# A hybrid encoder layer on eight cores: the SSM input bias moved from TensorE to GpSimd, more constant products, side work moved behind x

## The chip, the cores and the metric

The kernel runs on the eight cores of one Trainium2 chip. Each core computes 128 of the 1024 tokens of one layer, with all weights, and reads what it needs from HBM; the cores don't talk to each other. The metric is the device time of the slowest core in microseconds, the median of several runs. The profile is of one execution; times below are microseconds from the start of the core's span, on core 4, the slowest, where no other core is named.

Five engines matter: TensorE (PE; PEld is its weight load), VectorE (DVE), ScalarE (ACT), GpSimd (POOL) and the queues that issue transfers (SPq, ACTq, POOLq).

## The reference, cut to what matters

One layer: a token mixer of three branches (forgetting attention, a diagonal state space model (SSM), chunked attention), cross-attention, and a gated MLP with a short convolution. The change touches only the start of the mixer, where the inputs of the branches are projected from x:

```python
z = x @ w_in + b_in
fq, fk, fv, ff, su, cq, ck, cv, g_fox, g_ssm, g_ca = jnp.split(z, np.cumsum(_SPLITS)[:-1], axis=-1)
...
# in _s5, su is uf: each group of 16 channels drives 64 complex states
xr = jnp.einsum('bsgc,gpc->bsgp', ug, bbr)
xi = jnp.einsum('bsgc,gpc->bsgp', ug, bbi)
_, _, hr, hi = lax.associative_scan(_complex_linear_combine, (a_r, a_i, xr, xi), axis=1)
```

A core needs the SSM state at its first token, and so su, bias included, for all tokens before its own. For tokens that lie before the sequence's start (the first cores have fewer tokens before their own) the bias must not be added; a row of flags, valid_u, says where it counts.

## The kernel before, in words

Products with full float32 accuracy are done as three products: each operand is split into a high half (a copy in the type fp32r, by ScalarE) and a low half (the rest, by VectorE), and TensorE computes high·high, high·low and low·high. The halves of x are XH and XL, those of the weights WH and WL. Weights come in slots of 1 MB (two pieces, each a quarter of a ring of four); x comes in eight tiles of 128 channels, each with its piece of weight slot 0.

The start of the program, in TensorE's order:

- 12 products of constants (line 546), while nothing has arrived.
- The x part (`pe_first`, line 551): for each of the eight tiles of x the three products for seven blocks of prior tokens. A block is 128 tokens by 256 SSM channels in one PSUM bank; the first half of the channels. Before tile k, ScalarE makes its high halves (1368, 1369), VectorE its low halves (1730, 1733).
- The bias of these seven blocks, as two products each (`pe_su_bias`, line 538): the row of flags (VROWR) times the high and the low half of the bias row (SUBH, SUBL). The rows lie in partition 32 of tiles that GpSimd has cleared (1250).
- The forget logits (562), the SSM inputs of the core's own tokens (575), seven more blocks of prior tokens from weight slot 1 (592, each with its bias pair 538), eight transposes of the B matrices (1539).
- The keys of the forgetting attention, from weight slots 2 and 3, four blocks each (600). Before the first block of a slot TensorE waits for the slot's low halves (`wait_lo`). Behind the first block of the second key slot it turns a table of powers (1551), behind later ones it computes the start state from UTOK (634).

ScalarE copies each finished block from PSUM to UTOK (613). VectorE's order is a written one too: low halves of x, low halves of slot 1 (441), forget logits from PSUM (1754), powers of the state rates by doubling (`doubled`, 1704 to 1725), the B matrices (1782 to 1789), cumulative sums of the forget gates (`forget_sums`, 1818 to 1824), low halves of the first key slot (441), phases (1802 to 1807), low halves of the second key slot (441), the table (1813, 1814). Parts of it are small steps on 128x16 numbers, each waiting for the one before: `rates_in`, `angles`, `half_angles`, `first_step`, `doubled(1)` stand between the tiles of x. GpSimd sets up constants, issues eleven small loads once x has come so far (1271), stores the cumulative sums (1275), and is then idle until the scan.

SyncE's queue loads x and the slots; the load of slot 1 is issued when tile 5 of x has landed.

Of the kernel before, what the change touches and what calls it, by code (L numbers as in the profile page):

```python
# [18 lines left out]
F32 = mybir.dt.float32  # L19
F32R = mybir.dt.float32r  # L20
BF16 = mybir.dt.bfloat16
ALU = mybir.AluOpType
# [229 lines left out]
def hybrid_layer(nc, xT, x_own, memT, w_slots, w_ff, b_ff, b_cols, su_bias, valid_u, valid_k, fox_halo_mask,  # L252
                 ca_mask, ca_halo_mask, halo_on, g_row, b_row, back_count, lam_re, lam_im, log_dt, b_re, b_im, c_re, c_im,
                 ssm_d, rel, rel_halo, conv, ln_cols, cum_scratch, out):
    with ExitStack() as ctx:
# [41 lines left out]
        VROW, SUB = at("VROW", 203.25, PRIOR), at("SUB", 191.25, HALF)  # L297
        VROWR, SUBH, SUBL = at("VROWR", 161, PRIOR, F32R), at("SUBH", 193.25, HALF, F32R), at("SUBL", 164.5, HALF, F32R)
# [77 lines left out]


        params, wff_loaded, sub_loaded = sem("params_loaded"), sem("ff_weights_loaded"), sem("su_bias_loaded")
        sub_hi, sub_lo = sem("su_bias_hi"), sem("su_bias_lo")
# [4 lines left out]
        rates, bias_clear = sem("rates_loaded"), sem("bias_rows_cleared")  # L384
# [149 lines left out]
        def pe_su_bias(pe, j):  # L534

            _, _, a, b = BLOCKS[j]
            for part in (SUBH, SUBL):
                mm = pe.matmul(bank(block_bank(j))[:, 0:256], VROWR[:, P * b:P * b + P],
                               part[:, 256 * a:256 * a + 256], start=False, stop=(part is SUBL))
            mm.then_inc(blk_done, 1)  # L540

        def pe_first(pe):

            pe.wait_ge(wff_clear, 1)
            for _ in range(12):
                pe.matmul(bank(7)[:, 0:P], ONES[:, :], ONES[:, :], start=True, stop=True)
            for k in range(KD):
                for x_, w_, done in ((xh, wh, x_hi), (xh, wl, w0_lo), (xl, wh, x_lo)):
                    pe.wait_ge(done, k + 1)
                    for b in range(OUTER):  # L550
                        pe.matmul(bank(block_bank(b))[:, 0:256], x_[:, k, P * b:P * b + P], w0_slice(w_, k),
                                  start=(k == 0 and x_ is xh and w_ is wh), stop=False)
            pe.wait_ge(sub_hi, 2)
            pe.wait_ge(sub_lo, 1)
            for j in range(OUTER):
                pe_su_bias(pe, j)
            pe.wait_ge(wff_ready, 1)
            pe.wait_ge(xraw[KD - 1], 32)
            for k in range(KD):
                for c in range(S // FFT):  # L560
                    x0 = k * NX + K0 + FFT * c
                    mm = pe.matmul(bank(6)[FFM * c:FFM * c + FFM, 0:FFT], wf[:, k, :], XRAW[:, x0:x0 + FFT],
                                   start=(k == 0), stop=(k == KD - 1))
            mm.then_inc(ff_done, 1)
# [14 lines left out]
        def pe_block(pe, j):  # L579
            s, kind, a, b = BLOCKS[j]  # L580
            if j == (U1 if s == 1 else FIRST[s]):
                for q in (2 * s, 2 * s + 1):
                    wait_lo(pe, q)
            pe.wait_ge(blk_free, bank_before(j) + 1)
            dst = bank(block_bank(j))
            for k in range(KD):
                q, kk = 2 * s + k // 4, k % 4
                if kind in ("u", "fv", "cv"):
                    p0 = {"u": P * b, "fv": K0 + P * b, "cv": CA0 + (64 + P * (b - 1) if b else 0)}[kind]
                    w = slice(kk * 256, kk * 256 + 256)  # L590
                    for x_, w_ in ((xh, wh), (xh, wl), (xl, wh)):
                        mm = pe.matmul(dst[:, 0:256], x_[:, k, p0:p0 + P], w_(q)[:, w],  # L592
                                       start=(k == 0 and x_ is xh and w_ is wh),
                                       stop=(k == KD - 1 and x_ is xl and kind != "u"))
                else:
                    p0, n = {"fk": (K0 + HALF * b, HALF),
                             "ck": (CA0 + CK_CHUNK * b, CK_CHUNK)}[kind]
                    w = slice(kk * 256 + a % 2 * P, kk * 256 + a % 2 * P + P)
                    for i, (w_, x_) in enumerate(((wh, xh), (wh, xl), (wl, xh))):
                        mm = pe.matmul(dst[:, 0:n], w_(q)[:, w], x_[:, k, p0:p0 + n],  # L600
                                       start=(k == 0 and i == 0), stop=(k == KD - 1 and i == 2))
            if kind == "u":
                pe_su_bias(pe, j)
            else:
                mm.then_inc(blk_done, 1)

        def act_block(act, j):
            s, kind, a, b = BLOCKS[j]
# [15 lines left out]
        def pe_prior(pe, t):  # L624

            pe.wait_ge(tj_copied, TABLE_GROUPS)
            if t >= 2:
                pe.wait_ge(g_used, t - 1)
            pe.wait_ge(blk_free, SU_BLOCKS)
            for c in range(2):  # L630
                for g in range(2):
                    j0 = (2 * t + c) * P + 64 * g
                    c0 = 32 * t + 16 * g
                    mm = pe.matmul(bank(4 + t % 2)[64 * g:64 * g + 64, c * 16 * NPB:(c + 1) * 16 * NPB],  # L634
                                   TJ[:, j0:j0 + 64], utok[:, :, c0:c0 + 16], start=True, stop=True)
            mm.then_inc(g_done, 1)
# [609 lines left out]
        def _(pool):  # L1246
            pool.memset(ONES[:, :], 1.0 / D)
            pool.memset(WF[:, :], 0.0).then_inc(wff_clear, 1)
            for rows_ in (VROWR, SUBH, SUBL):
                pool.memset(rows_[:, :].bitcast(F32), 0.0).then_inc(bias_clear, 1)  # L1250
            pool.memset(IDN[:, :], 0.0)
            pool.memset(IDB[:, :], 0.0)
            pool.memset(CMB[:, :], 0.0)
# [101 lines left out]

        @block.scalar
        def _(act):
            act.dma_start(WFF[:, :], w_ff).then_inc(wff_loaded, 16)
            for dst, src in ((SP[:, 0:16], lam_re), (SP[:, 16:32], lam_im), (SP[:, 32:48], log_dt)):
                act.dma_start(dst, src).then_inc(rates, 16)  # L1360
            act.dma_start(VROW[32:33, :], valid_u).then_inc(sub_loaded, 16)
            act.dma_start(SUB[32:33, :], su_bias).then_inc(sub_loaded, 16)
            act.wait_ge(wff_loaded, 16)
            act.wait_ge(wff_clear, 1)
            act.activation(wf[:, :, 0:8], v3(WFF, KD, 8), ACT.Copy).then_inc(wff_ready, 1)
            for k in range(KD):
                act.wait_ge(xraw[k], 32)
                act.activation(w0_slice(wh, k), w0_slice(raw_piece, k), ACT.Copy).then_inc(w0_hi, 1)
                act.activation(xh[:, k, :], XRAW[:, k * NX:(k + 1) * NX], ACT.Copy).then_inc(x_hi, 1)
                if k == 0:  # L1370
                    act.wait_ge(rates, 48)
                    act.activation(spv(4), spv(2), ACT.Exp).then_inc(sa, 1)
                elif k == 1:
# [7 lines left out]
            act.wait_ge(sub_loaded, 32)  # L1381
            act.wait_ge(bias_clear, 3)
# [272 lines left out]
        def _(dve):  # L1655
# [72 lines left out]
            for k in range(KD):  # L1728
# [6 lines left out]
                if k == 0:  # L1735
# [9 lines left out]
            dve.wait_ge(sub_hi, 1)  # L1745
            dve.wait_ge(bias_clear, 3)
            TT(SUBL[32:33, :], SUB[32:33, :], SUBH[32:33, :].bitcast(F32), ALU.subtract).then_inc(sub_lo, 1)
# [363 lines left out]
```

## Time and profile before

| | |
|---|---|
| median of 3 runs | 612.67 us (612.5 to 613.63) |
| span of the profiled execution, slowest core (4) | 610.5 us, 2.2 below the median |
| spans of the other cores | 607.4 to 609.3 us (core 2: 609.3) |
| TensorE busy | 592.5 us, 97% of the span |
| VectorE, ScalarE, GpSimd busy | 326.8, 202.2, 92.9 us |
| chain that ended last | TensorE 91%, VectorE 3%, transfers 2%, ScalarE 2% |

The page's map of the span, in 40 slices of 15.3 us, each digit the busy share in tenths:

```profile
PE   6999999999999999999999999999999999999994
DVE  3789992465767664124641535440513174446894
ACT  3728314212122211233552634331424042113670
POOL 3300000000044466302320620000101010000000
PEclk7999999999999999999999999999999999999998
```

TensorE is busy in every slice but the first and the last, at full granted clock but in the first and the last. VectorE is full in slices 4 to 6, 46 to 92 us, behind the stretch that the change edits.

### The profile page before, as it was taken

How to read it: one execution, taken by the hardware profiler on the slowest of the kernel's cores; microseconds unless marked ns; L12 is line 12 of the kernel's file. 1: busy time of each engine (PE TensorE's matmuls, PEld its weight loads, DVE VectorE, ACT ScalarE, POOL GpSimd, SP SyncE). 2: the span in 40 equal slices, each digit the busy share in tenths (PEclk: the TensorE clock that was granted, in tenths of full speed). 3: DMA queues.
4: the chain of work that ended last, by engine and by line, in shares of the span. 5: the costliest groups of instructions: out<-in, count | busy, mean ns of one | idle time of the engine just before them, and what ended most of it. 6: DMA issues, size and time to landing. Idle time of an engine off the chain costs nothing.

```text
span 610.5 us, 11896 instructions; the slowest of 8 cores (607.4 to 610.5 us)
## 1 busy us (share of the span) xinstructions
PE 592.5 (97%) x4963; PEld 558.1 (91%) x4963; DVE 326.8 (54%) x892; ACT 202.2 (33%) x406; POOL 92.9 (15%) x160
## 2 busy tenths in 40 slices
PE   6999999999999999999999999999999999999994
PEld 6989887799999999987888989999999999999994
DVE  3789992465767664124641535440513174446894
ACT  3728314212122211233552634331424042113670
POOL 3300000000044466302320620000101010000000
PEclk7999999999999999999999999999999999999998
DMA  7812213010110223699995855999484988999201
GB/s 215 248 56 88 71 31 107 1 70 3 70 52 19 105 74 143 166 301 324 319 355 180 288 200 162 304 341 358 156 280 159 298 290 281 285 305 297 76 1 34
DMA packets 19610, 108.56 MB, mean 178 GB/s; under 512 B 3346, under 2 KB 4914, under 8 KB 8420
## 3 DMA queue, kind: packets, MB, share of 16 engines
q1 hardware_dynamic: 15408, 97.01, 47.8%
q0 software_dynamic: 3568, 10.73, 6.3%
q8 instruction: 39, 0.64, 0.4%
q10 hardware_dynamic: 580, 0.06, 0.1%
q14 instruction: 15, 0.12, 0.1%
HBM read 107.23 MB, written 0.56 MB: 177 GB/s over the span
## 4 chain that ended last, share of the span: by engine, by line
PE 91%; DVE 3%; DMA 2%; ACT 2%; SPq 1%; issue 1%; DVEq 0%
PE PS L516 32%; PE PS L592 17%; PE PS L600 13%; PE PS L1615 8%; PE PS L1133 5%; PE PS L787 2%; PE PS L801 2%; DMA RAW<-in_w_slots 2%; PE PS L634 1%; PE PS L849 1%; PE PS L575 1%; PE PS L531 1%; PE PS L671 1%; PE PS L684 1%; PE PS L853 1%; PE PS L1092 1%
## 5 line engine op out<-in xcount | busy, mean ns | idle before, releaser
L516 PE MATMUL PS<-XF,RAW 128*128 128x130 f32 (+1 forms) x768 | 86.3, 275 | 0.0
L516 PEld LDWEIGHTS PS<-XF,RAW 128*128 128x128 f32 x768 | 86.0, 191 | 0.2 <-issue 0.2
L592 PE MATMUL PS<-WH,XH 128*128 128x256 f32 x280 | 80.3, 287 | 0.0
L592 PE MATMUL PS<-WL,XH 128*128 128x256 f32 x280 | 78.6, 281 | 0.0
L592 PE MATMUL PS<-WH,XL 128*128 128x256 f32 x280 | 78.5, 281 | 0.0
L516 PE MATMUL PS<-XRES,RAW 128*128 128x130 f32 x512 | 60.0, 276 | 0.0
L516 PEld LDWEIGHTS PS<-XRES,RAW 128*128 128x128 f32 x512 | 58.3, 190 | 1.2 <-issue 1.0
L592 PEld LDWEIGHTS PS<-WH,XH 128*128 128x128 f32 x280 | 52.7, 188 | 2.3 <-ACT VC L613 0.4
L592 PEld LDWEIGHTS PS<-WL,XH 128*128 128x128 f32 x280 | 52.8, 188 | 0.0
L592 PEld LDWEIGHTS PS<-WH,XL 128*128 128x128 f32 x280 | 52.7, 188 | 0.0
L600 PE MATMUL PS<-XH,WH 128*128 128x512 f32 (+1 forms) x128 | 46.6, 364 | 0.0
L600 PE MATMUL PS<-XH,WL 128*128 128x512 f32 (+1 forms) x128 | 46.0, 360 | 0.0
L600 PE MATMUL PS<-XL,WH 128*128 128x512 f32 (+1 forms) x128 | 46.0, 359 | 0.0
L895 DVE CUSTOM_DVE_ANT_0 SB<-PS,MB 128x1024 f32<-128x1024 f32 (+1 forms) x16 | 16.4, 1025 | 32.6 <-PE PS L787 17.2
L495 DVE TENSOR_TENSOR WKL<-RAW,WKH 128x1024 fp32r<-128x1024 f32 x16 | 18.9, 1221 | 17.5 <-ACT WKH L488 17.5
L600 PEld LDWEIGHTS PS<-XH,WH 128*128 128x128 f32 x128 | 24.1, 188 | 3.3
L600 PEld LDWEIGHTS PS<-XH,WL 128*128 128x128 f32 x128 | 24.1, 188 | 2.8
L600 PEld LDWEIGHTS PS<-XL,WH 128*128 128x128 f32 x128 | 24.1, 188 | 2.7
L735 POOL TENSOR_TENSOR YG<-T 128x130 f32<-128x130 f32 x16 | 7.7, 480 | 122.7 <-DVE T L700 122.6
L1171 DVE TENSOR_TENSOR WDL<-RAW,WDH 128x1024 fp32r<-128x1024 f32 (+1 forms) x24 | 25.8, 1129 | 0.0
L1512 ACT ACTIVATE GL<-CV 128x128 f32<-128x128 f32 x22 | 6.8, 310 | 56.8 <-DVE CV L1991 56.8
L1133 PE MATMUL PS<-WDH,HPH 128*128 128x256 f32 x88 | 25.0, 284 | 0.0
(378 smaller groups left out, 1252.9 us busy)
## 6 DMA issues: line engine op xcount, KB each, us to landing
RAW<-in_w_slots SPq DMA_DIRECT2D x87, 1024.0 KB, 6.7
XRAW<-in_xT SPq DMA_DIRECT2D x8, 513.0 KB, 8.4
MB<-cum_scratch POOLq DMA_DIRECT2D x8, 512.0 KB, 15.7
MB<-in_rel POOLq DMA_DIRECT2D x8, 320.0 KB, 5.6
RAW<-in_w_slots SPq DMA_DIRECT2D x8, 128.0 KB, 10.7
MRAW<-in_memT POOLq DMA_DIRECT2D x1, 1024.0 KB, 16.2
XRES<-in_x_own POOLq DMA_DIRECT2D x1, 520.0 KB, 4.7
GROW<-in_g_row POOLq DMA_DIRECT2D x1, 512.0 KB, 9.6
```

The source lines that it names most:

```text
L495: dve.tensor_tensor(WKL[HOME[n]][:, c], RAWS[HOME[n]][:, c], WKH[i % 2][:, c].bitcast(F32), ALU.subtract).then_inc(mem_lo, 1)
L516: mm = pe.matmul(dst[:, f, t], w[:, c0:c0 + P], x[:, k, t], start=(k == 0), stop=(k == nk - 1))
L592: mm = pe.matmul(dst[:, 0:256], x_[:, k, p0:p0 + P], w_(q)[:, w], start=(k == 0 and x_ is xh and w_ is wh), stop=(k == KD - 1 and x_ is xl ...
L600: mm = pe.matmul(dst[:, 0:n], w_(q)[:, w], x_[:, k, p0:p0 + n], start=(k == 0 and i == 0), stop=(k == KD - 1 and i == 2))
L735: pool.tensor_tensor(YG[:, g:g + OWN], t4(0), t4(1), ALU.add).then_inc(yadd, 1)
L787: mm = pe.matmul(PS[:, c0:c0 + w], q[r, p, HALO:OWN], keys[r, p, k0 + c:k0 + c + w], start=True, stop=(kind != "fox" or not last))
L801: mm = pe.transpose(turn_bank(u, g)[:, i * P:(i + 1) * P], src[:, col:col + P], IDN[:, :])
L895: dve.tensor_tensor_reduce(prob_tile(u)[:, 0:n], PS[:, c0:c0 + n], bias, 1.0, LOWEST, ALU.add, ALU.max, MX[:, b:b + 1]).then_inc(s_sum, 1)
L1133: mm = pe.matmul(dst, hp_tile(x, k), w, start=(k == 0 and i == 0), stop=(k == FF_TILES - 1 and i == 2))
L1171: dve.tensor_tensor(WDL[HOME[q // 2]][:, c0:c0 + w], raw_piece(q)[:, 0:w], WDH[d % WD_RING][:, 0:w].bitcast(F32), ALU.subtract).then_inc(w ...
L1512: act.activation(GL[:, i % 2 * QN:(i % 2 + 1) * QN], CV[:, i % 2 * QN:(i % 2 + 1) * QN], ACT.Gelu_apprx_tanh).then_inc(gelu_done, 1)
L1615: mm = pe.matmul(dst[:, f, :], a, b, start=(k == 0 and t == 0), stop=(k == KD - 1 and t == 2))
```

## The change

- The bias products are gone, with their rows, halves and waits. In their place GpSimd loads the bias broadcast to all partitions (SUBB) and the flags as columns (VCOL, one number per token of a block), and for each of the 14 blocks multiplies 256 bias numbers by the block's flag (into SUBM) and adds them to the block in UTOK once ScalarE has copied it. The first seven additions stand ahead of GpSimd's load of VK8, the other seven behind its store of the cumulative sums. The state products wait for all 14.
- 28 constant products instead of 12.
- ScalarE: the load of the forget weights (WFF) and their copy move from ahead of x to behind the rates and behind x; the row conversions go. The wait for the rates moves from behind tile 0 to behind tile 1.
- VectorE: `rates_in` moves from behind tile 0 to behind tile 1; `first_step` and `doubled(1)` move from between tiles 5, 6 and 7 to behind the low halves of slot 1.

```diff
-            for rows_ in (VROWR, SUBH, SUBL):
-                pool.memset(rows_[:, :].bitcast(F32), 0.0).then_inc(bias_clear, 1)
...
+            pool.dma_start(SUBB[:, :], su_bias.partition_broadcast(P)).then_inc(sub_loaded, 16)
+            with nc.allow_non_contiguous_dma("a column of flags per block of tokens"):
+                pool.dma_start(VCOL[:, :], valid_u.rearrange("o (n p) -> p (o n)", p=P)).then_inc(sub_loaded, 16)
+
+            def bias_inputs(a):
+
+                for j, (_, kind, half, b) in enumerate(BLOCKS):
+                    if kind == "u" and half == a:
+                        c = slice(256 * a, 256 * a + 256)
+                        n = NPB * a + b
+                        tmp = SUBM[:, n % 2 * 256:n % 2 * 256 + 256]
+                        if n >= 2:
+                            pool.wait_ge(u_biased, n - 1)
+                        pool.tensor_scalar(tmp, SUBB[:, c], VCOL[:, b:b + 1], None,
+                                           ALU.mult).then_inc(masked_bias, 1)
+                        pool.wait_ge(masked_bias, n + 1)
+                        pool.wait_ge(blk_free, j + 1)
+                        pool.tensor_tensor(utok[:, b, c], tmp, utok[:, b, c], ALU.add).then_inc(u_biased, 1)
+
+            pool.wait_ge(sub_loaded, 32)
+            bias_inputs(0)
             pool.wait_ge(blk_done, U1)
             pool.dma_start(VK8[0:8, :], valid_k).then_inc(vk_loaded, 16)
             pool.wait_ge(cum_ready, 1)
             pool.dma_start(cum_scratch, FFE[0:8, :]).then_inc(cum_out, 16)
+            bias_inputs(1)
...
-            for _ in range(12):
+            for _ in range(28):
                 pe.matmul(bank(7)[:, 0:P], ONES[:, :], ONES[:, :], start=True, stop=True)
...
-            pe.wait_ge(sub_hi, 2)
-            pe.wait_ge(sub_lo, 1)
-            for j in range(OUTER):
-                pe_su_bias(pe, j)
...
-            if kind == "u":
-                pe_su_bias(pe, j)
-            else:
-                mm.then_inc(blk_done, 1)
+            mm.then_inc(blk_done, 1)
...
-            pe.wait_ge(blk_free, SU_BLOCKS)
+            pe.wait_ge(u_biased, 2 * NPB)
...
-            act.activation(SUBH[32:33, :], SUB[32:33, :], ACT.Copy).then_inc(sub_hi, 1)
-            act.activation(VROWR[32:33, :], VROW[32:33, :], ACT.Copy).then_inc(sub_hi, 1)
+            act.wait_ge(wff_loaded, 16)
+            act.wait_ge(wff_clear, 1)
+            act.activation(wf[:, :, 0:8], v3(WFF, KD, 8), ACT.Copy).then_inc(wff_ready, 1)
...
-                elif k == 5:
-                    first_step()
-                elif k == 6:
-                    doubled(1)
...
             for q in range(2, RING):
                 split_lo(dve, q)
-            doubled(2)
+            first_step()
+            for m in range(1, 3):
+                doubled(m)
```

GpSimd's order before, from the last small loads to the scan (DMA is the issue of a transfer; YG<-T is the first addition of the scan):

```order
L1271 DMA CONV<-in_conv 128x88
L1271 DMA LNC<-in_ln_cols 128x32
L1273 DMA VK_93<-in_valid_k 8x1024
L1275 DMA cum_scratch<-FFE 8x1024
L735 TENSOR_TENSOR YG<-T_101 128x130
```

And now, from the last added load to the second pair behind the store of the sums:

```order
L1259 DMA VCOL<-in_valid_u 128x7x1
L1270 TENSOR_SCALAR SUBM<-SUBB,VCOL 128x256
L1274 TENSOR_TENSOR UTOK<-SUBM,UTOK 128x256
...
L1274 TENSOR_TENSOR UTOK<-SUBM,UTOK 128x256
L1279 DMA VK_93<-in_valid_k 8x1024
L1281 DMA cum_scratch<-FFE 8x1024
L1270 TENSOR_SCALAR SUBM<-SUBB,VCOL 128x256
L1274 TENSOR_TENSOR UTOK<-SUBM,UTOK 128x256
L1270 TENSOR_SCALAR SUBM<-SUBB,VCOL 128x256
L1274 TENSOR_TENSOR UTOK<-SUBM,UTOK 128x256
```

Where nothing stood, seven pairs stand ahead of the load of VK8 and seven behind the store of the sums.

VectorE's order before, around the sixth tile of x (XL and WL are low halves, SP and PRM the tiles of the small steps):

```order
L1733 TENSOR_TENSOR XL<-XRAW,XH 128x1026
L1714 TENSOR_TENSOR SP<-SP 128x16
L1715 TENSOR_SCALAR PRM<-SP 128x16
L1716 SCALAR_TENSOR_TENSOR PRM<-SP 128x16
L1704 TENSOR_TENSOR SP<-PRM 128x16
L1705 TENSOR_TENSOR SP<-PRM 128x16
L1706 TENSOR_TENSOR SP<-SP 128x16
L1707 TENSOR_SCALAR SP<-SP 128x16
L1708 TENSOR_TENSOR PRM<-PRM,SP 128x16
L1709 TENSOR_TENSOR PRM<-PRM,SP 128x16
L1730 TENSOR_TENSOR WL<-RAW_106,WH 128x256
```

And now, from the sixth tile's low half to the small steps:

```order
L1734 TENSOR_TENSOR XL<-XRAW,XH 128x1026
L1731 TENSOR_TENSOR WL<-RAW_104,WH 128x256
L1734 TENSOR_TENSOR XL<-XRAW,XH 128x1026
L1731 TENSOR_TENSOR WL<-RAW_104,WH 128x256
L1734 TENSOR_TENSOR XL<-XRAW,XH 128x1026
L440 TENSOR_TENSOR WL<-RAW_105,WH 128x1024 x2
L1715 TENSOR_TENSOR SP<-SP 128x16
L1716 TENSOR_SCALAR PRM<-SP 128x16
L1717 SCALAR_TENSOR_TENSOR PRM<-SP 128x16
L1705 TENSOR_TENSOR SP<-PRM 128x16
```

The nine steps of `first_step` (and the ten of `doubled(1)`) have moved from between the tiles to behind the two low halves of slot 1.

## Rows read from the trace of the kernel before

**Rows 1.** Chain of waits in order of time, 0 to 200 us: start, us, engine, line.

```profile
31.95 1.10 PE PS L551 x7
33.05 1.67 PE PS L538 x14
34.72 3.59 PE PS L562 x64
...
48.50 0.24 PE PS L538 x2
...
68.13 27.93 PE PS L600 x120
```

**Rows 2.** Timeline of TensorE around x: start, us, line, operation, count, idle time before.

```profile
1.25 4.48 PE L546 MATMUL PS<-ONES 128*128 128x128 f32 x24 [1.25 <-POOL WF L1248]
9.97 1.86 PE L551 MATMUL PS<-WH,XH 128*128 128x256 f32 x7 [4.24 <-ACT XH L1369]
...
24.57 1.00 PE L551 MATMUL PS<-WH,XH 128*128 128x256 f32 x7
...
27.07 0.99 PE L551 MATMUL PS<-WH,XH 128*128 128x256 f32 x7
```

**Rows 3.** Busy time by stretch, all engines; the 0.50 is TensorE's granted clock.

```profile
7.91:14.74 6.83, 4.77 (x22) 4.77 (x23) 4.09 (x9) 4.41 (x9) 0.00 (x0) 0.50 0.95 314
```

**Rows 4.** Timeline of ScalarE: x tile 5, slot 1, last block of first key slot.

```profile
23.12 1.04 ACT L1369 ACTIVATE XH<-XRAW 128x1026 fp32r<-128x1026 f32 x1
...
29.18 2.01 ACT L437 ACTIVATE WH<-RAW 128x1024 fp32r<-128x1024 f32 x2 [0.91 <-DMA RAW<-in_w_slots]
...
90.50 0.69 ACT L620 ACTIVATE KTF<-PS,BC 128x512 f32<-128x512 f32 x1 [4.90 <-PE PS L600]
```

**Rows 5.** Timeline of VectorE: side work, logits, low halves of both key slots.

```profile
25.34 0.17 DVE L1714 TENSOR_TENSOR SP<-SP 128x16 f32<-128x16 f32 x1
...
27.18 0.42 DVE L1730 TENSOR_TENSOR WL<-RAW,WH 128x256 fp32r<-128x256 f32 x1
...
34.91 0.18 DVE L1722 TENSOR_TENSOR SP<-PRM 128x16 f32<-128x16 f32 x1
...
36.37 0.18 DVE L1709 TENSOR_TENSOR PRM<-PRM,SP 128x16 f32<-128x16 f32 x1
38.43 2.00 DVE L1754 TENSOR_SCALAR FFB<-PS,DC 8x256 f32<-8x256 f32 x4 [1.89 <-issue]
...
63.21 2.34 DVE L441 TENSOR_TENSOR WL<-RAW,WH 128x1024 fp32r<-128x1024 f32 x2
...
86.30 2.36 DVE L441 TENSOR_TENSOR WL<-RAW,WH 128x1024 fp32r<-128x1024 f32 x2
```

**Rows 6.** Timeline of VectorE at two places where GpSimd adds.

```profile
195.29 2.75 DVE L441 TENSOR_TENSOR WL<-RAW,WH 128x1024 fp32r<-128x1024 f32 x2
...
297.88 0.29 DVE L1894 SCALAR_TENSOR_TENSOR TG<-TG,PS 128x130 f32<-128x130 f32 x1 [2.92 <-ACT TG L1448]
298.21 1.22 DVE L1896 SCALAR_TENSOR_TENSOR GATES<-GATES,TG 128x130 f32<-128x130 f32 x1
```

**Rows 7.** Timeline of GpSimd: a clearing of 256 columns, and the same two places.

```profile
0.88 0.32 POOL L1248 MEMSET WF<- 128x256 f32 x1
...
195.19 0.42 POOL L743 TENSOR_TENSOR HH<-P 128x130 f32<-128x130 f32 x1 [0.84 <-DVE P L720]
195.56 1.40 POOL L744 TENSOR_TENSOR HH<-P 128x130 f32<-128x130 f32 x1
...
297.88 1.40 POOL L1335 TENSOR_TENSOR MBH<-MBH,CAMH 128x576 f32<-128x576 f32 x1 [5.76 <-DMA MBH<-in_rel_halo]
```

**Rows 8.** Line 1896 alone: count, ns shortest/median/longest, first and last start.

```profile
L1896 DVE SCALAR_TENSOR_TENSOR GATES<-GATES,TG x8: 294/295/1217, 293.6 to 317.4; 128x130 f32<-128x130 f32 x8
```

**Rows 9.** Timeline of TensorE on core 2: the turned tables.

```profile
94.52 1.91 PE L1551 MATMUL PS<-IDN,TT 128*128 128x128 f32 x16
```

**Rows 10.** Timeline of ScalarE on core 2: slot 1.

```profile
29.08 2.01 ACT L437 ACTIVATE WH<-RAW 128x1024 fp32r<-128x1024 f32 x2 [1.73 <-DMA RAW<-in_w_slots]
```

More of the change, by code:

```diff
@@ L296, in hybrid_layer @@
         VK8 = at("VK8", 120.5, S)
-        VROW, SUB = at("VROW", 203.25, PRIOR), at("SUB", 191.25, HALF)
-        VROWR, SUBH, SUBL = at("VROWR", 161, PRIOR, F32R), at("SUBH", 193.25, HALF, F32R), at("SUBL", 164.5, HALF, F32R)
+        SUBB, VCOL, SUBM = at("SUBB", 161, HALF), at("VCOL", 163, NPB), at("SUBM", 163.125, HALF)
         BACKN = at("BACKN", 167, P)
@@ L378, in hybrid_layer @@
         params, wff_loaded, sub_loaded = sem("params_loaded"), sem("ff_weights_loaded"), sem("su_bias_loaded")
-        sub_hi, sub_lo = sem("su_bias_hi"), sem("su_bias_lo")
+        masked_bias, u_biased = sem("su_bias_masked"), sem("prior_inputs_biased")
         xraw = [sem(f"x_loaded{k}") for k in range(KD)]
@@ L383, in hybrid_layer @@
         w0_hi, w0_lo, w_hi, w_lo = sem("w_first_hi"), sem("w_first_lo"), sem("w_hi"), sem("w_lo")
-        rates, bias_clear = sem("rates_loaded"), sem("bias_rows_cleared")
+        rates = sem("rates_loaded")
         pair_done, pr_act, pr_dve = sem("pair_done"), sem("pair_emptied_by_act"), sem("pair_emptied_by_dve")
@@ L532, in pe_unscaled_pair @@
             mm.then_inc(pair_done, 1)
[L534 to L539, printed above, removed]
-            mm.then_inc(blk_done, 1)
         def pe_first(pe):
             pe.wait_ge(wff_clear, 1)
-            for _ in range(12):
+            for _ in range(28):
                 pe.matmul(bank(7)[:, 0:P], ONES[:, :], ONES[:, :], start=True, stop=True)
@@ L550, in pe_first @@
                     for b in range(OUTER):
-                        pe.matmul(bank(block_bank(b))[:, 0:256], x_[:, k, P * b:P * b + P], w0_slice(w_, k),
-                                  start=(k == 0 and x_ is xh and w_ is wh), stop=False)
-            pe.wait_ge(sub_hi, 2)
-            pe.wait_ge(sub_lo, 1)
-            for j in range(OUTER):
-                pe_su_bias(pe, j)
+                        last = k == KD - 1 and x_ is xl
+                        mm = pe.matmul(bank(block_bank(b))[:, 0:256], x_[:, k, P * b:P * b + P], w0_slice(w_, k),
+                                       start=(k == 0 and x_ is xh and w_ is wh), stop=last)
+                        if last:
+                            mm.then_inc(blk_done, 1)
             pe.wait_ge(wff_ready, 1)
@@ L593, in pe_block @@
                                        start=(k == 0 and x_ is xh and w_ is wh),
-                                       stop=(k == KD - 1 and x_ is xl and kind != "u"))
+                                       stop=(k == KD - 1 and x_ is xl))
                 else:
@@ L601, in pe_block @@
                                        start=(k == 0 and i == 0), stop=(k == KD - 1 and i == 2))
-            if kind == "u":
-                pe_su_bias(pe, j)
-            else:
-                mm.then_inc(blk_done, 1)
+            mm.then_inc(blk_done, 1)
         def act_block(act, j):
@@ L1357, in _ @@
         def _(act):
-            act.dma_start(WFF[:, :], w_ff).then_inc(wff_loaded, 16)
             for dst, src in ((SP[:, 0:16], lam_re), (SP[:, 16:32], lam_im), (SP[:, 32:48], log_dt)):
                 act.dma_start(dst, src).then_inc(rates, 16)
[L1361 to L1365, printed above, removed]
             for k in range(KD):
@@ L1369, in _ @@
                 act.activation(xh[:, k, :], XRAW[:, k * NX:(k + 1) * NX], ACT.Copy).then_inc(x_hi, 1)
-                if k == 0:
+                if k == 1:
                     act.wait_ge(rates, 48)
                     act.activation(spv(4), spv(2), ACT.Exp).then_inc(sa, 1)
-                elif k == 1:
+                    act.dma_start(WFF[:, :], w_ff).then_inc(wff_loaded, 16)
+                elif k == 2:
                     act.wait_ge(su, EXP_STEP)
@@ L1380, in _ @@
                     act.activation(spv(12), spv(10), ACT.Sin).then_inc(sa, 1)
-            act.wait_ge(sub_loaded, 32)
-            act.wait_ge(bias_clear, 3)
-            act.activation(SUBH[32:33, :], SUB[32:33, :], ACT.Copy).then_inc(sub_hi, 1)
-            act.activation(VROWR[32:33, :], VROW[32:33, :], ACT.Copy).then_inc(sub_hi, 1)
+            act.wait_ge(wff_loaded, 16)
+            act.wait_ge(wff_clear, 1)
+            act.activation(wf[:, :, 0:8], v3(WFF, KD, 8), ACT.Copy).then_inc(wff_ready, 1)
             for q in range(2, RING):
@@ L1734, in _ @@
                    ALU.subtract).then_inc(x_lo, 1)
-                if k == 0:
+                if k == 1:
                     rates_in()
@@ L1740, in _ @@
                     half_angles()
-                elif k == 5:
-                    first_step()
-                elif k == 6:
-                    doubled(1)
-            dve.wait_ge(sub_hi, 1)
-            dve.wait_ge(bias_clear, 3)
-            TT(SUBL[32:33, :], SUB[32:33, :], SUBH[32:33, :].bitcast(F32), ALU.subtract).then_inc(sub_lo, 1)
             for q in range(2, RING):
                 split_lo(dve, q)
-            doubled(2)
+            first_step()
+            for m in range(1, 3):
+                doubled(m)
             dve.wait_ge(ff_done, 1)
```

## The prediction, made before the changed kernel was timed

> **What bounds the kernel now.** I read four views, in this order. The chain of waits, in order of time, says that TensorE sets the end nearly everywhere: after its first products (31.95 us) it runs through products with x, bias products, forget logits, own inputs, inputs again and the keys without a hole [rows 1]. So a piece taken from TensorE early is worth its length, as long as the operands of the next piece are there. The timeline of TensorE shows the one long hole, 4.24 us ahead of x, and the clock table what came of it: half clock (1.2 GHz) from 7.91 to 14.74 us [rows 2, 3]. The timelines of ScalarE and VectorE say how late the operands are. VectorE is the one to look at: from 38.43 us it works without a hole worth naming to the low halves of the second key slot, which start at 86.30 us and end at 88.66 [rows 5]; TensorE starts the products that need them at 90.3 us, where the last of the four blocks before is ready to copy [rows 4]. That is 1.6 us of slack. For the first key slot it is 68.13 us against 65.55, 2.6 us of slack [rows 1, 5]. **TensorE is the bound, but VectorE follows it by less than the change wants to save.**
>
> **The change part by part,** on core 4, the profiled and slowest one. Its span of 610.5 us stands against a median of 612.67; I keep the 2.2 us between them.
>
> TensorE. The 28 bias products go: 14 in 1.67 us, and 7 pairs of 0.24 us, 3.35 us in all [rows 1]. In the x part, the last high half of tile 5 is ready at 24.16 us (23.12 + 1.04) [rows 4]. A tile of x takes TensorE 2.50 us [rows 2], so with tiles 5, 6 and 7 behind it the part ends at 31.65 us instead of 33.05. This needs full clock from the start and VectorE's side work out of tiles 5 to 7; the 28 constant products give the first (12 of them took 4.5 us, so 28 reach to about 9 to 11 us, and x starts at 9.97), the moves give the second. From the forget logits to the keys TensorE needs 68.13 - 34.72 = 33.4 us, less 1.7 of pairs, 31.7. It reaches the keys at 63.4 us, 4.7 us earlier.
>
> VectorE. Between x and the forget logits stand now the low halves of slot 1 and then all three steps of side work: the first step (25.34 to 27.15 us) and two doublings of 1.64 us each (34.91 to 36.55), 5.1 us [rows 5]. The halves wait for slot 1, whose load the change does not touch: ScalarE starts on it at 29.18 us [rows 4], and two conversions and the last subtraction take 3.4 us. So the logits are read from 29.18 + 3.4 + 5.1 = 37.7 us, against 38.43: 0.7 us gained, not 4.7. From there VectorE needs 27.1 us to the low halves of the first key slot and 50.2 us to those of the second [rows 5]. If nothing else changed, TensorE would wait at 63.4 until 64.8 us, be at the second key slot at 64.8 + 22.2 = 87.0, and wait until 87.9. The net gain would be 90.3 - 87.9 = 2.4 us.
>
> GpSimd. It gets 14 pairs of operations of 128x256, a product by the flag and an addition, seven from about 34 us (when the blocks are copied) and seven behind the cumulative sums at 64 us. In time it hides them: it has nothing else to do, and the blocks are wanted by the state products only some 40 us later. What it does not hide is the port. Rows of this kernel show it: GATES<-GATES,TG, a VectorE operation with both inputs in SBUF, takes 295 ns in the median of eight, and 1.22 us when it starts at 298.21 in the middle of GpSimd's addition (297.88 to 299.28); the operation before it, beside the same addition but with an input in PSUM, takes its usual 0.29 us [rows 6 to 8]. And the other way round: GpSimd's addition at 195.56 takes 1.40 us instead of 0.42 beside two VectorE subtractions, and these take 2.75 us instead of 2.36 [rows 5 to 7]. They take turns, one whole operation each. Every step of VectorE's side work, its doublings, the steps of the B matrices and the phases have their inputs in SBUF; in this chain only the reading of the logits (2.0 us) has not.
>
> Price. An addition of 256 columns lies between 0.42 us for 130 and 1.40 us for 576 [rows 7], 0.69 us by the line through them. For the product by a flag I have no row; the nearest are the clearing of 256 columns, 0.32 us [rows 7], and the addition, 0.69; I take 0.45, as it has one input. VectorE's blocked operation went on 0.15 us before GpSimd's record ended (298.21 + 1.22 - 0.295 = 299.13 against 299.28), so a pair holds the port for 0.30 + 0.54 = 0.84 us, 14 pairs for 11.8 us. Off go about 0.1 us for each of the 28 operations (the gaps that VectorE has anyway between linked steps, and what GpSimd waits for it), and 1.2 us for the part of the first seven that runs beside the logits. Left are 7.8 us by which VectorE is late at the second key slot: 87.9 + 7.8 = 95.7 us, against 90.3 before, 5.4 us lost. Bounds: zero, if the additions fell into VectorE's waits or if small operations slipped through; and with 0.69 us for the product (1.08 us a pair, 15.1 us) 11 us.
>
> The Trainium skill's page SBUF — State Buffer, section "SBUF: two separate sides", says that the shared pair of ports is an exclusive lock, held for the full instruction by a GpSimd operation or by a VectorE operation with two SBUF inputs, whichever starts first. The trace agrees on the lock, but its rows give it back 0.15 us before the record's end; with the full 1.14 us a pair VectorE would be some 12 us late and the sum 4 us higher.
>
> Other cores. Core 2 has the second longest span; its second key slot began at 94.52 - 5.55 = 89.0 us (the turned tables stand behind its first block), and slot 1 is converted from 29.08 us [rows 9, 10]. The same sum gives 29.08 + 3.4 + 5.1 + 50.2 + 7.8 = 95.6, 6.6 us lost: 609.3 + 6.6 = 615.9, the same as core 4 (610.5 + 5.4).
>
> The clock. TensorE would wait about 4 us or more ahead of the first key slot and 3 ahead of the second. The one hole of 4.24 us in the trace was followed by 6.83 us at half clock, which costs 3.4 us [rows 2, 3]. A fall in the first is swallowed by the wait at the second; one behind the second is paid. It is not sure to come; between 0 and 3.4 us I take 1.7. **Forecast: 615.9 + 1.7 + 2.2 = 619.8 us.**
>
> The other edits. The constant products have a bound on the other side too: where x comes early they would hold it up by 1 to 2 us, which the wait at the keys swallows. Moved side work of ScalarE (0.26 us behind x in place of two row conversions) and one more wait for the rates, now behind tile 1, stand before tiles that arrive later; nothing. The added loads go out behind eleven others on GpSimd's queue, and nobody but the additions waits for them.
>
> **The rivals.**
> Not held: VectorE's steps of 16 columns slip through, or the additions run in its waits. Then the gain is the one of the chain without them: core 4 gains 2.4 us, core 2 1.2, both end at 608.1 us, 610.3 with what lies around, faster. For it speaks that the blocked operations in the rows were larger (130 and 1024 columns), against it that the row with 130 columns waited for its whole rest. It decides at one point: whether the first doublings after 34 us keep their pace of 1.64 us.
> Held in part: GpSimd's operations are shorter, or half of them meet logits, copies or waits. VectorE is 4 us late, core 2 at 609.3 - 1.2 + 4 = 612.1: 614.3 us.
> Held for more (product at 0.69 us, or the full hold of the page), with a fall of the clock: 619 + 3.4 + 2.2, about 624 us.
> All kept: the low halves are early enough and TensorE keeps its 4.7 us: 608.0. Against it stands the 1.6 us of slack.
>
> **How the numbers follow.** Forecast (616.5 to 622) 0.55; held in part 0.2, of which 0.05 so little that it ends within the measurement; held for more 0.07; not held 0.15; all kept 0.03. 0.2% is 1.2 us, about what a measurement of this kernel can tell from no change. Faster: 0.18; same: 0.05; slower: 0.77. The range leaves out the two fast cases and the far end: 612.5 to 624.
>
> **What would show it.** In the profile after: the doublings on VectorE between 34 and 46 us and the phases from 66 us are stretched from 1.64 us to 2.5 or more while GpSimd works, operations of 0.18 us show 0.4 to 0.7; GpSimd's additions show more than 0.69 us. TensorE waits for the low halves of both key slots, 5 us and 3 us, and the second begins near 95.7 us. The x part ends near 31.6 us at full clock, and there are no products on bias rows. It is wrong if the doublings keep their pace, if TensorE's waits at the key slots are below 2 us, or if the slot-1 load comes earlier and VectorE with it.

## The result: slower, 621.1 us against 612.6

| | before | after |
|---|---|---|
| median of the runs | 612.59 us (4 runs) | 621.12 us (619.81 to 621.48, 4 runs) |
| ratio of the times | | 1.0125, 95% interval 1.0107 to 1.0142 |
| span of core 4, the slowest | 610.5 us | 618.0 us |
| TensorE starts the second key slot, core 4 | 90.3 us | 96.4 us |
| TensorE waits for low halves of the key slots | 0 | 10.1 us |

Ratios are against runs of before on the same chip. On the chip of experiment 4 the records show a clock of 0.81 for stretches behind 240 us, and both kernels take some 19 us more; there only the ratio is to be read.

The page of the profile after. Its part 1, two rows of part 2, and the first line of the chain:

```profile
PE 594.3 (96%) x4967; PEld 559.3 (90%) x4967; DVE 334.7 (54%) x891; ACT 200.6 (32%) x404; POOL 118.9 (19%) x187
...
PE   9999597999999999999999999999999999999994
...
PEclk9999798999999999999999999999999999999998
...
PE 80%; DVE 12%; DMA 4%; ACT 1%; SPq 1%; issue 1%; DVEq 0%
```

TensorE has two dips that before did not have, in the fifth and seventh slice (62 to 77 us and 93 to 108 us), and the clock dips with them. VectorE now holds 12% of the chain, in before 3%. The table of TensorE's waits (us in total, times, the longest) names them:

```profile
PE PS L590 <- DVE WL L440: 10.1, 2, 6.7
PE PS L918 <- ACT SQ L977: 1.5, 1, 1.5
```

TensorE's timeline (start, us, engine, line, operation, and in brackets the idle time before it), from the constant products to the two key slots and the first turned table; the two rows behind it are before's second key slot and first turned table:

```profile
1.25 9.37 PE L537 MATMUL PS<-ONES 128*128 128x128 f32 x56 [1.25 <-POOL WF L1235]
10.37 1.07 PE L543 MATMUL PS<-WH,XH 128*128 128x256 f32 x7
...
29.47 0.98 PE L543 MATMUL PS<-WH,XL 128*128 128x256 f32 x7
30.38 3.66 PE L552 MATMUL PS<-XRAW,WF 128*32 128x256 f32 x64
...
68.98 0.77 PE L590 MATMUL PS<-XH,WH 128*128 128x512 f32 x1 [6.73 <-DVE WL L440]
...
96.40 0.77 PE L590 MATMUL PS<-XH,WH 128*128 128x512 f32 x1 [3.38 <-DVE WL L440]
...
103.43 0.82 PE L1552 MATMUL PS<-IDN,TT 128*128 128x128 f32 x6
```

```profile
90.30 0.40 PE L600 MATMUL PS<-XH,WH 128*128 128x512 f32 x1
...
95.90 1.91 PE L1551 MATMUL PS<-IDN,TT 128*128 128x128 f32 x16
```

The hole of [rows 2] ahead of x is gone and the x part ends at 30.4 us instead of 33.05. TensorE reaches the keys at 62.3 us (68.98 - 6.73) instead of 68.1, and stands still for 6.7 us; at the second slot for 3.4 us more. From the first turned table to the end it is 618.0 - 103.43 = 514.6 us, in before 610.5 - 95.90 = 514.6: all of the 7.5 us lies ahead of the tables. 6.1 us of it is the later start of the second slot, and 1.4 us its first block, which takes 7.0 instead of 5.6 us at half clock (1.2 GHz, granted from 96.0 to 99.4 us on this core).

Why VectorE is late stands in its timeline, against that of GpSimd (these rows answer to [rows 5] and [rows 7]). VectorE:

```profile
30.25 2.36 DVE L440 TENSOR_TENSOR WL<-RAW,WH 128x1024 fp32r<-128x1024 f32 x2 [3.65 <-ACT WH L436]
...
36.14 0.17 DVE L1708 TENSOR_SCALAR SP<-SP 128x16 f32<-128x16 f32 x1
36.35 0.73 DVE L1709 TENSOR_TENSOR PRM<-PRM,SP 128x16 f32<-128x16 f32 x1
36.99 0.17 DVE L1710 TENSOR_TENSOR PRM<-PRM,SP 128x16 f32<-128x16 f32 x1
37.20 0.34 DVE L1723 TENSOR_TENSOR SP<-PRM 128x16 f32<-128x16 f32 x1
37.46 0.18 DVE L1724 TENSOR_TENSOR SP<-PRM 128x16 f32<-128x16 f32 x1
...
40.59 2.00 DVE L1750 TENSOR_SCALAR FFB<-PS,DC 8x256 f32<-8x256 f32 x4
```

GpSimd:

```profile
36.30 0.73 POOL L1274 TENSOR_TENSOR UTOK<-SUBM,UTOK 128x256 f32<-128x256 f32 x1
37.01 0.94 POOL L1270 TENSOR_SCALAR SUBM<-SUBB,VCOL 128x256 f32<-128x256 f32 x1
```

A step of 16 columns that takes 0.19 us takes 0.73 us when it is issued behind the start of the addition at 36.30, and ends 0.05 us behind the addition's record, so it went on 0.14 us before that record's end. Beside the product, whose record is longer (0.94 us), one step takes 0.34 us and the next ones run freely. The four two-input steps that products catch in this stretch go on 0.31 to 0.36 us behind the product's start (here 37.20 + 0.34 - 0.18 = 37.36, behind 37.01), not near its end. The logits are read at 40.6 us, 2.9 us later than the sum without the pairs has it, and the low halves of the second key slot start at 93.94 us instead of 86.30.

### The profile page after: what moved, and what is told of

It reads as the page before. It is cut to its first block, busy times and chain, and to the rows that moved or that the text cites. A ratio compares the mean times of both kernels' runs of the same rounds, so it can differ in the third digit from the quotient of the medians.

```text
span 618.0 us, 11935 instructions; the slowest of 8 cores (615.4 to 618.0 us)
## 1 busy us (share of the span) xinstructions
PE 594.3 (96%) x4967; PEld 559.3 (90%) x4967; DVE 334.7 (54%) x891; ACT 200.6 (32%) x404; POOL 118.9 (19%) x187
## 4 chain that ended last, share of the span: by engine, by line
PE 80%; DVE 12%; DMA 4%; ACT 1%; SPq 1%; issue 1%; DVEq 0%
PE PS L515 32%; PE PS L582 13%; PE PS L590 9%; PE PS L1616 7%; PE PS L1120 5%; DMA RAW<-in_w_slots 3%; PE PS L774 2%; PE PS L788 2%; PE PS L621 1%; PE PS L836 1%; PE PS L530 1%; PE PS L658 1%; DVE WL L440 1%; PE PS L671 1%; DVE DBL L1801 1%
## 5 line engine op out<-in xcount | busy, mean ns | idle before, releaser
L590 PE MATMUL PS<-XH,WH 128*128 128x512 f32 (+1 forms) x128 | 48.1, 376 | 10.1 <-DVE WL L440 10.1
L882 DVE CUSTOM_DVE_ANT_0 SB<-PS,MB 128x1024 f32<-128x1024 f32 (+1 forms) x16 | 16.4, 1025 | 32.6 <-PE PS L774 17.2
```

The costliest lines, as they stand in the source:

```text
L882: dve.tensor_tensor_reduce(prob_tile(u)[:, 0:n], PS[:, c0:c0 + n], bias, 1.0, LOWEST, ALU.add, ALU.max, MX[:, b:b + 1]).then_inc(s_sum, 1)
```

## The experiments

**1. What the pairs cost, and which half of a pair.** Four kernels on one chip, the fourth in experiment 2. No pairs at all, and with the product or the addition alone; all three leave out the bias of the prior inputs. The edit for no pairs:

```diff
-            pe.wait_ge(u_biased, 2 * NPB)
+            pe.wait_ge(blk_free, SU_BLOCKS)
...
-            bias_inputs(0)
-            bias_inputs(1)
```

> The changed kernel without GpSimd's 14 pairs (the inputs of the prior block stay without their bias; the two added loads stay). Theory (the pairs' hold on VectorE is the whole loss): VectorE reads the logits at 37.7 us instead of 40.6, its low halves of the first key slot begin at 64.8 - 2.4 = 62.4 and those of the second at 85.5 instead of 93.9; TensorE starts the second key slot at about 87.9 instead of 96.4. The time falls from 621.1 by 8.5 us and by what the clock falls cost (0 to 1.7): 611 to 612.5, at or a little under the 612.6 of before. Rival (VectorE is late because its side work now stands behind x): the second key slot stays at 94 us or later and the time above 617 us.

> The changed kernel with GpSimd's 14 products by the flag and without the 14 additions (the inputs of the prior block stay without their bias). Theory, from the trace of the changed kernel (VectorE's steps start and end freely inside most of a product's 0.93 us, and one of them is stretched by 0.17 us near its start): a product costs VectorE about 0.2 us, 14 of them under 3 us; second key slot at 88 to 91 us, time 611 to 614.5. Rival (the product holds the port for its record, 0.93 - 0.15 us): 14 x 0.78 less the gaps, some 8 to 9 us; second key slot at 96, time 620 us.

> The changed kernel with GpSimd's 14 additions (of rows of zeros, cleared once) and without the products. Theory: the addition is what holds VectorE, 0.4 to 0.55 us each: 14 of them 6 to 7.5 us; second key slot at 94 to 95.5, time 617 to 620 us. Rival (product and addition share the hold evenly): 4 us, second key slot at 92, time 615 us.

| core 4 | low halves of slot 1 | of second key slot | between | ratio to before |
|---|---|---|---|---|
| pairs (the changed kernel, on its own chip) | 30.25 | 93.94 | 63.7 | 1.0125 (1.0107 to 1.0142) |
| no pairs | 29.72 | 84.89 | 55.2 | 0.9971 (0.9955 to 0.9988), 610.33 us |
| products only | 29.88 | 87.25 | 57.4 | 0.9998 (0.9987 to 1.0008), 612.55 us |
| additions only | 30.22 | 91.54 | 61.3 | 1.0085 (1.0058 to 1.0112), 618.12 us |

The third column is VectorE's own work between two fixed pieces of it, so it does not depend on when x came. The pairs take 8.5 us of it (8.4 to 8.9 on the other cores), the products 2.2 us (0.16 each; 1.9 to 2.3 us on the other cores), the additions 6.1 us (0.44 each; 6.5 to 6.8 us on the other cores). The two add up to the pairs, within 0.5 us on every core. The pairs are the whole loss and more: without them the ratio falls by 1.5%, and the rest of the change, the 3.35 us taken from TensorE included, gains 0.3%. The times lie where the theories put them, no pairs 0.7 us under its range. VectorE's steps beside products only, and beside additions only:

```profile
35.58 0.19 DVE L1708 TENSOR_TENSOR PRM<-PRM,SP 128x16 f32<-128x16 f32 x1
35.68 0.38 DVE L1709 TENSOR_TENSOR PRM<-PRM,SP 128x16 f32<-128x16 f32 x1
36.10 0.18 DVE L1722 TENSOR_TENSOR SP<-PRM 128x16 f32<-128x16 f32 x1
...
32.46 7.08 POOL L1272 TENSOR_SCALAR SUBM<-SUBB,VCOL 128x256 f32<-128x256 f32 x7 [3.30 <-ACT UTOK L600]
```

```profile
35.47 0.62 DVE L1722 TENSOR_TENSOR PRM<-SP 128x16 f32<-128x16 f32 x1
36.00 0.17 DVE L1723 SCALAR_TENSOR_TENSOR PRM<-PRM 128x16 f32<-128x16 f32 x1
36.21 0.60 DVE L1702 TENSOR_TENSOR SP<-PRM 128x16 f32<-128x16 f32 x1
...
37.58 0.65 DVE L1705 TENSOR_SCALAR SP<-SP 128x16 f32<-128x16 f32 x1
...
33.83 5.06 POOL L1269 TENSOR_TENSOR UTOK<-SUBM,UTOK 128x256 f32<-128x256 f32 x7 [3.27 <-DMA VCOL<-in_valid_u]
```

Seven products stand 7.08 us end to end, and beside each of the first six one step of 0.18 us takes 0.26 to 0.40 us while the rest run; the seventh meets the logits, which are read from PSUM. Seven additions stand 5.06 us, and beside each of them one step takes 0.60 to 0.73 us, with at most one free step between two held ones. The row at 37.58 shows that a step with one SBUF input is held too.

**2. The bias back on TensorE.** The 28 bias products, the row conversions and VectorE's wait for them are restored in the changed kernel; what is left of the change are the constants and the moved side work.

```diff
+            for j in range(OUTER):
+                pe_su_bias(pe, j)
...
-            pool.dma_start(SUBB[:, :], su_bias.partition_broadcast(P)).then_inc(sub_loaded, 16)
-            bias_inputs(0)
-            bias_inputs(1)
```

> The changed kernel with the bias back as 28 products of TensorE (as before), so only the 28 constant products and the moved side work are left of the change. Theory: TensorE reaches the keys 3.35 us later than in the changed kernel, at 65.6 us, where the low halves (64.8 us, no hold) are ready; second key slot near 88 us, so the same time as without any pairs, 610 to 612.5 us: what the bias products took was covered by VectorE. Rival (the bias products lay on the path that sets the end): 3.35 us above the kernel without pairs, about 614 us.

611.67 us, ratio 0.999 (0.9979 to 1.0001). That is in the theory's range, but 1.3 us above no pairs, where I had expected the same; the two intervals overlap by a little. TensorE does not wait at the key slots on any core. Core 4 is as early there as without pairs (64.3 and 86.8 us; without pairs 64.3 and 87.4, both behind the waits below), but in this profile its x part ended 1.3 us earlier. The slowest core is core 1, whose x part ended only at 33.3 us. In the mean of the eight cores the turned tables begin at 93.66 us against 91.93 without pairs, and the x part ends at 30.6 against 30.4: some 1.5 of the 3.35 us are paid, and the rest is covered by the waits that the kernel without pairs has. It also says what the constants and the moves are worth by themselves: 0.1%, with no change inside the interval.

Core 4 without pairs, TensorE at the two key slots:

```profile
64.28 0.47 PE L590 MATMUL PS<-XH,WH 128*128 128x512 f32 x1 [1.93 <-DVE WL L440]
...
87.35 0.47 PE L590 MATMUL PS<-XH,WH 128*128 128x512 f32 x1 [0.46 <-DVE WL L440]
```

**3. The pairs elsewhere, and VectorE's order.** Four kernels on a second chip. The pairs go behind VectorE's tables; the new order puts the low halves ahead of the forget sums and of the phases, and the tables in two parts:

```diff
-            bias_inputs(0)
-            bias_inputs(1)
+            pool.wait_ge(tt_ready, 1)
+            bias_inputs(0)
+            bias_inputs(1)
...
-            pe.wait_ge(u_biased, 2 * NPB)
+            pe.wait_ge(u_biased, NPB if t < ST // 2 else 2 * NPB)
...
+            split_lo(dve, 4)
+            split_lo(dve, 5)
             forget_sums()
...
+                        split_lo(dve, 6)
+                        split_lo(dve, 7)
                         dve.wait_ge(cum_out, 16)
```

> The changed kernel with all 14 pairs of GpSimd moved behind VectorE's tables (about 92 us), and the state products of the first eight tiles waiting only for the first seven pairs, whose columns they read. Nothing is left out. Theory (what costs is where the pairs stand, beside VectorE's chain to the second key slot, and not that GpSimd does them): VectorE's low halves of the second key slot begin at 85 us as without pairs; seven pairs of 1.74 us end near 104 us, the first state product is due at about 104.8; 610 to 611.5 us. Rival (the pairs hold VectorE wherever they stand, or the state products wait for them): 2 us or more above the kernel without pairs, 612.5 us or more.

> As the kernel with the late pairs, and VectorE's order changed: the low halves of the first key slot ahead of the forget sums, those of the second ahead of the phases, and the tables in two parts, the one that is turned first ahead. Theory (VectorE's order, not its sum of work, makes TensorE wait for the key slots): no wait at the first key slot (62.3 us), none at the second (84.7 us, against 90.3 of before), the first table part ready at 89.5 for its turn at 90.3: 5.5 us under before, 607 us. Rival (the low halves of the second key slot are not to be had earlier, since their load or their conversion is late, or the tables are now waited for): no better than with the late pairs alone, 610 us.

> VectorE's new order as in the kernel before in this list, but the pairs of GpSimd where the changed kernel has them. Theory (the pairs take 8.5 us from VectorE in either order): no long wait at the key slots any more, but the tables are ready 8.5 us later, at 98 us, and TensorE waits some 6 to 8 us ahead of the first turned table; the gain of the order is lost again, 613 to 617 us. Rival (only the key slots matter): 607 to 609 us, as with late pairs.

> VectorE's new order, with the bias as 28 products of TensorE and no pairs on GpSimd. Theory: with VectorE out of the way the bias products are on the path and cost their 3.35 us: 610 to 611 us, 3 us above the kernel with late pairs and the new order. Rival (they stay covered): the same time as that kernel.

| kernel | time | ratio to before |
|---|---|---|
| late pairs | 615.52 us | 1.0036 (1.0023 to 1.0049) |
| late pairs, new order | 615.15 us | 1.0033 (1.002 to 1.0046) |
| pairs in place, new order | 618.43 us | 1.008 (1.0059 to 1.01) |
| bias on TensorE, new order | 612.10 us | 0.9981 (0.9967 to 0.9994) |

The first two miss what I expected by 4 and 8 us, the third by 1.4. TensorE's waits, late pairs with the old order (core 0, the slowest) and with the new (core 5, the slowest):

```profile
PE PS L621 <- POOL UTOK L1274: 3.7, 1, 3.7
...
PE PS L590 <- DVE WL L440: 2.0, 2, 1.6
```

```profile
PE PS L621 <- POOL UTOK L1274: 6.2, 1, 6.2
```

At the key slots little or nothing is left to wait for, as the theory has it, but the first state product now waits for the seventh pair. GpSimd, new order, core 5:

```profile
90.57 2.88 POOL L1270 TENSOR_SCALAR SUBM<-SUBB,VCOL 128x256 f32<-128x256 f32 x1 [24.73 <-DVE TT L1816]
93.54 1.13 POOL L1274 TENSOR_TENSOR UTOK<-SUBM,UTOK 128x256 f32<-128x256 f32 x1
94.65 1.89 POOL L1270 TENSOR_SCALAR SUBM<-SUBB,VCOL 128x256 f32<-128x256 f32 x1
```

Here it is GpSimd that is held, by VectorE's table products and low halves: its first product takes 2.88 us instead of 0.93. So it does with the old order, where the seventh pair ended at 107.5 us and not at 104: 2 us are this hold, 1.5 the tables, which were ready at 93.45 us on that core and not at 92; the product was due at 103.9 us, near the 104.8 of the expectation. In the new order the first state product is itself due at 99.8 us, since it moves up with the rest; there the due time failed too. The clock then falls to half behind the wait, for 3.4 or 6.8 us on nearly every core. With the pairs in place and the new order, VectorE is as late as in the changed kernel, and TensorE waits for it one step further on, ahead of the turned tables (core 7, the slowest):

```profile
99.92 1.33 PE L1556 MATMUL PS<-IDN,TT 128*128 128x128 f32 x5 [6.83 <-DVE TT L1815]
```

So the rival "only the key slots matter" falls. The bias on TensorE in the new order is no better than in the old one (0.9981 against 0.999; turned tables at 93.70 against 93.66 us in the mean), with no wait at the key slots in either: TensorE is the bound in both, and VectorE's order gives it nothing. I had expected 1 to 2 us less.

**4. The state products later too.** Three kernels on a third chip, the one with the cut clock. The first two state products move two key blocks back, the others two to a block:

```diff
-for _t, _b in enumerate([1, 1, 2, 2, 3, 3] + [4, 4, 5, 6, 7, 8, 9, 10, 10, 11]):
+for _t, _b in enumerate([3, 3, 4, 4, 5, 5, 6, 6, 7, 7, 8, 8, 9, 9, 10, 11]):
```

> The kernel with late pairs and VectorE's new order, and the state products too moved later: the first two behind the fourth key block of the second slot (about 111 us) instead of behind the second (99.8 us), the others two to a block behind it. Theory (TensorE's wait of 6.2 us for the biased inputs at 99.8 us, and the half clock that followed it, was all that took the gain): seven pairs are done at 106, 5 us before they are wanted; TensorE keeps the 3.3 us by which it was ahead of the kernel without pairs; 606.5 to 608 us. Rival (VectorE's share of the state products, now packed two to a block of 2.8 us, becomes late, or TensorE waits for it): 609 to 612 us.

> The changed kernel with late pairs and the state products moved later, VectorE's order as in the changed kernel. Theory (the change's loss is where its pairs stand): as the kernel without pairs, 610 to 611 us, 3 us above the run before in this list, and 2 us under before. Rival (pairs on GpSimd cost wherever they stand, by their hold on the low halves of the next slot or on the state products): 612.5 us or more.

> The first kernel of this list with 12 constant products ahead of x instead of 28. Theory: TensorE is idle for about 4 us ahead of x and its clock falls for 3.4 to 6.8 us of the x products; with VectorE out of the way the x part then ends 2 to 2.6 us later, near 32.5 us, and nothing behind it gives that back: 2 to 2.6 us above the first kernel. Rival (the x products follow the conversions of ScalarE and VectorE, and the delay is swallowed there or at a later wait): less than 0.6 us above it.

| kernel | ratio to before |
|---|---|
| late pairs, new order, late state products | 0.9925 (0.9909 to 0.9941), 626.74 us against 631.36 |
| the same with VectorE's old order | 0.9949 (0.9929 to 0.9968) |
| the first with 12 constants | 0.9924 (0.9911 to 0.9937) |

All waits for the biased inputs are gone and both are faster than before. The second says that the pairs as such cost nothing measurable where VectorE has time: with the old order and the pairs late its turned tables begin at 91.94 us in the mean, without pairs at 91.93, and it is 0.5% under before, no worse than with no pairs (0.3%); its late state products have a part in the 0.5 (experiment 5). VectorE's new order is worth 1.6 us here (626.74 against 628.35), about half of the 3 us expected. And the 28 constants are worth nothing: with 12, four of the eight cores did have half clock for 3.4 to 6.8 us ahead of 15.3 us, but x starts at 8.2 us in the mean of the cores instead of 9.7, and the x part ends at the same time, 30.44 against 30.51 us. Here the rival holds: the x products follow the conversions.

**5. The best kernel again, on a chip with its whole clock.**

> The best of the earlier kernels once more (late pairs, late state products, VectorE's low halves early, nothing left out), on a chip drawn anew, since in its first run every core of the chip, with either kernel, had its clock cut to 0.81 for stretches behind 240 us, and both kernels took some 19 us more. Theory (its turned tables begin 5.5 us earlier than those of before, and nothing behind them gives that back): 607 to 608 us against 612.6 to 613.5 of before, a ratio of 0.991. Rival (part of the gain is lost behind the key slots once the clock is whole, since the loads of the later slots then bound): 610 us or more, a ratio above 0.995.

608.07 us (606.95 to 608.37, 5 runs) against 612.96, ratio 0.9913 (0.9899 to 0.9927). It leaves nothing out and is faster than both kernels. No wait for low halves, tables or biased inputs is left; TensorE's three longest, core 4:

```profile
PE PS L543 <- ACT XH L1371: 2.0, 2, 1.6
PE PS L918 <- ACT SQ L977: 1.5, 1, 1.5
PE PS L537 <- POOL WF L1235: 1.3, 1, 1.3
```

The total is as expected, the way to it is not quite: the turned tables begin 2.7 us earlier in the mean of the cores (91.2 against 93.9), not 5.5: the x part ended 1.1 us later here than in this kernel's first run (31.6 against 30.5 in the mean), and core 4, from which I had counted, was the latest core of before. Another 1.1 us is gained behind the tables (606.0 - 92.54 = 513.5 instead of 514.6; 0.9 in the mean of the cores). The late state products are the likely cause, as the new order without them (bias on TensorE) shows 514.6 to 515.1; it was not tried apart. Against the bias on TensorE in the same order the kernel gains 0.7%, 4.2 us, about what the 3.35 us of the products and this 1.1 us come to.

## The prediction against its steps: right in time, the product right by luck

- *VectorE follows TensorE by less than the change wants to save.* Right. Without pairs TensorE still waits 2.4 us at the key slots, and the second begins at 87.35 us (87.9 in the sum, with slot 1 half a microsecond later). The "not held" case, 610.3 us, is what that kernel took: 610.33.
- *The logits from 29.18 + 3.4 + 5.1 us.* Right: slot 1 is converted from 29.16 us, VectorE's side work starts at 32.53 us (32.6 in the sum), and only the pairs make it 40.6.
- *The pairs hold VectorE, 7.8 us.* Near in sum, 8.5 us, and right in mechanism for the additions. Less its 0.1 us of gaps the sum has 0.44 us for an addition and 0.20 for a product; measured are 0.44 (0.49 at most on other cores) and 0.16. The addition is right step by step: it lasts 0.73 us (0.69 in the sum) and lets go 0.14 us before its record ends (0.15). The product is right by luck: it lasts 0.93 us, not 0.45, and by the prediction's own rule, its length less 0.15 and 0.1, it would cost 0.68 us, 14 of them 9.5 us instead of 2.2. The rule fails for the product, and the short length made up for it. The 1.2 us taken off for the logits do not show: the parts alone make 8.3 us, together 8.5.
- *The full hold, 12 us late.* Not so here. The additions hold VectorE nearly for their whole length (0.73 us steps), and the products' rows do not show it: seven products back to back, 7.08 us, let most of VectorE's two-input steps through and cost 0.95 us (40.18 - 29.88 against 39.07 - 29.72 us from the low halves of slot 1 to the operation behind the logits). The Trainium skill's page SBUF — State Buffer, section "SBUF: two separate sides", says that of a VectorE operation with two SBUF inputs and a GpSimd operation that reads SBUF, as product and addition both do, the one that starts first has the pair for its whole instruction. For the addition the trace agrees but for the last 0.14 us; for the product the measurement decides.
- *Second key slot at 95.7 us.* Measured 96.40 on core 4, 0.7 us more, all of it from the pairs. Core 2, the other one of the sum, began at 96.1 (95.6) and ended at 616.2 us (615.9).
- *The clock, 1.7 us between 0 and 3.4.* 1.4 us paid on core 4. Every core's clock fell behind the first wait and four of the eight also behind the second, where it is paid.
- *TensorE's waits of 5 and 3 us.* 6.7 and 3.4 (4.1 to 6.7 and 2.1 to 3.4 over the cores). The first is longer because TensorE came 1.1 us earlier than in the sum (62.3 for 63.4 us).
- *x part ends at 31.65 us.* 30.38 on core 4: the last tiles of x landed earlier. This step misses for another reason too: it credited full clock and the moved side work with 1.4 us. In the mean of the eight cores the x part ends at 30.96 us in before and at 30.5 in after, and 12 constants do as well as 28. The gain that core 4 shows is mostly that its x came late in before's profile.
- *2.2 us around the span.* 3.1 us, as the profiled run, 619.81 us, is the fastest of the four and the median stands above it; this with the 0.4 us that the span is longer makes the 1.3 us between 619.8 and 621.1.

## What to carry to other kernels

An engine that is idle is not free: work given to GpSimd costs VectorE about half a microsecond for each two-input operation of 256 columns that meets a chain of small VectorE steps, however short these are, so it belongs where VectorE waits anyway. Only fp32 was tried. Before taking work off the busiest engine, add up how far the second one is behind it; here 3.35 us taken from TensorE could bring 2.4, and brought 2.3 once the pairs were gone. And when work is moved behind a chain, its reader moves up too: work out the due time again in the new schedule.

## What the runs showed of the hardware

- GpSimd's product with a scalar per partition (128x256, fp32) takes 0.93 us, its addition of two tensors of the same size 0.73 us. The one-tensor product is the longer of the two and costs VectorE the shorter time: 0.16 against 0.44 us.
- The turn goes both ways: beside VectorE's subtractions of 1024 columns the product took 2.20 us (after, 67.48 us) and 2.88 us (late pairs).
- Every wait of TensorE of 4.1 to 6.9 us for low halves, tables or biased inputs was followed by half clock, for 3.4 to 10.2 us. Among the shorter ones the length did not decide: in products only, waits of 1.86, 2.40 and 2.89 us (cores 7, 0 and 4) were followed by 3.4 us at half clock and one of 3.41 us (core 3) by none, nor was one of 3.66 us (late pairs, core 7); without pairs none of the waits, up to 2.33 us (core 3), was.
- On the chip of experiment 4 the cores showed, two by two at the same times, a granted clock of 0.81 for 15.1 us at a time on one die (4 to 22 us on the other), nearly all of it behind 249 us. The mean clock of a core was 0.95 to 0.97 in the three profiled runs there, instead of 0.99 and more.
